# A two-layer decoder trunk: straight-line layers, heads and quads; the gates and the first two dense tiles computed k by k; the next layer's first weight tiles loaded and split before the layer ends

## The chip, the cores and the metric

The kernel runs on one core of a Trainium2 chip. The metric is the device time of one execution in microseconds, as the median of several executions. The kernel before took 756.22 us (three runs, 754.1 to 756.46). TensorE is called PE here, VectorE DVE, ScalarE ACT, GpSimd POOL and SyncE SP; SP issues all the DMAs.

## The reference

The trunk has two layers over 272 tokens (16 meta tokens and 256 of the sequence) of width 1024. Cut to what matters:

```python
for l in range(2):
    x = rmsnorm(h, norm_mix[l])
    q, k, v, ig, fg, g_m, cx, cb, cc, g_c = split(x @ w_in[l])       # 56 tiles of 128 columns, and 8 gate columns
    hm = headnorm(mlstm(q, k, v, ig + b, log_sigmoid(fg + b)))        # 4 heads, stabilised by a running maximum
    y = sigmoid(g_m) * hm + sigmoid(g_c) * (cb * conv3(cc * cx))
    h = h + y @ w_out[l]                                              # 8 tiles
    t = rmsnorm(h, norm_ffn[l])
    top group of 4 by t @ w_group; top 2 of its 4 experts by t @ w_router; weights w
    h = h + sum over the chosen experts e of w_e * (silu(t @ w_gate[e]) * (t @ w_up[e])) @ w_down[e]
return rmsnorm(h, norm_final)[16:]
```

## The kernel before, in words

The residual h lies transposed in SBUF, as 8 blocks k of 128 features by 272 tokens (`h_t`). Weights come from HBM in tiles of 128 x 1024 float32 (512 KB). For dense tiles, ACT makes the float16 high part (`hi_dense`, L485) and DVE the low part (`lo_dense`, L692), and PE adds three float16 products for each of 8 blocks k: 24 matmuls of 272 columns (`dense`, L1082 to L1084). Each dense tile accumulates in one of two PSUM banks (tile number modulo 2), so tile i cannot start before tile i-2 has been read out.

A layer runs in these stages.

- **Norm.** ACT squares h (L494), PE averages the squares over the features (`mean_square`, L1077), ACT makes the reciprocal root with Ln and Exp (`rms`, L499 and L501). DVE scales each block (`norm`, L704), ACT makes its high part (L506), DVE its low part (L701). Two of DVE's weight splits, for tiles 0 and 1, stand inside and behind this loop.
- **Gates.** PE multiplies the 8 blocks with the gate columns (three matmuls each, target `misc`). Then PE does dense tile 0 (q) and tile 1 (k). From the gates, DVE and ACT compute the running sum and maximum (L783 to L802). In DVE's program order the split of tile 2 and the read-out of tile 0 (L818) stand behind that chain.
- **Heads.** Four heads of 14 dense tiles, numbered in a head as q, k, v0, v1, gm0, gm1 and so on. In head 0, PE does the tile v0, then `decay_arguments` (L1096 to L1107), then the tile v1.
- **Output projection** (8 tiles) and **router**: DVE's chain of small operations L919 to L976, then `fill_slots` and the gather of the tokens.
- **Experts.** 16 experts in four quads. Each quad loads 16 gate-and-up tiles and 8 down tiles, computes (L1341, L1209), and adds into h (`combine`, L1135; DVE L1065). If an expert has more than 64 tokens, the four quads are run again in a further round; the number of rounds is known only on the chip.

Layers, heads and quads are hardware loops (`Fori`) on every engine, with `If` blocks for what only the first head or the last quad does. All semaphore targets are computed from loop registers, and `rounds_before` reads the count of rounds from SBUF into a register. SP's queue holds, in order: the first 7 dense tiles of a layer (behind a wait for the last down product of the layer before, L383), the others each behind a split that frees its buffer, and the expert tiles. The first instruction of a layer on DVE is L762, which copies the layer's parameters.

Of the kernel before, what the change touches and what calls it, by code (L numbers as in the profile page):

```python
# [35 lines left out]
P = 128  # L36
# [68 lines left out]
OPEN = 1  # L105

# [19 lines left out]
def ring_use(l, use, slot):  # L126

    return l * ((DENSE - slot + RING - 1) // RING) + use


def build(nc, h_in, params, norm_final, dense_w, moe_w, out):
    with ExitStack() as ctx:
# [23 lines left out]
        prm = sb("prm", [P, C_ALL])  # L156
# [105 lines left out]
        prm_loaded = sem("prm_loaded")  # L262
        consts = sem("consts")
# [90 lines left out]

        def y_ps(p, dh):
            return num[:, dh, :] if p == 0 else acc[dh][:, :]

        def rounds_before(eng, l):

            if eng is not nc.vector:  # L360
                eng.wait_ge(rounds_ready, OPEN + l)
            return eng.value_load(rounds_at[0:1, bass.ds(l, 1)], min_val=0, max_val=DEPTH * ROUNDS)
# [7 lines left out]
        NORM_CONST = 2  # L370


        @block.sync
        def _(sp):
# [4 lines left out]
            sp.dma_start(fin_gain[:, :], norm_final).then_inc(prm_loaded, 16)  # L379

            def load_dense(l, n, slot):

                sp.wait_ge(lo_done, l * DENSE + n + 1)  # L383
                sp.dma_start(raw[:, slot, :], dense_w[l, n]).then_inc(raw_landed[slot], 16)

            def load_gu(l, q, qd, p, tiles=range(GU_TILES)):

                for i in tiles:

                    sp.wait_ge(gu_done, (qd * 2 + p) * KP + i // 2 + 1)  # L390
                    sp.dma_start(gu_slot(p, i), moe_w[l, (q * 2 + p) * PER_PAIR + i]).then_inc(gu_landed[p][i], 16)

            def load_down(l, q, qd, p):
                for i in range(2 * FT):

                    sp.wait_ge(down_split, (qd * 2 + p) * DOWN + i + 1)
# [3 lines left out]
            def load_quad(l, q, qd):  # L400

                load_gu(l, q, qd, 0, range(GU_TILES // 2))
                load_down(l, q, qd, 0)
                load_gu(l, q, qd, 0, range(GU_TILES // 2, GU_TILES))
                load_gu(l, q, qd, 1)
                load_down(l, q, qd, 1)

            with sp.Fori(0, DEPTH) as l:
                first = rounds_before(sp, l)
                for n in range(RING):  # L410
                    if n == 0:

                        sp.wait_ge(down_done, 2 * FT + first * QUADS * 2 * FT)
                    load_dense(l, n, n)
                with sp.Fori(0, HEADS) as h:
                    for i in range(PER_HEAD):
                        load_dense(l, RING + h * PER_HEAD + i, i % RING)

                    with sp.If(h == 0):
                        load_gu(l, 0, first * QUADS, 0)  # L420
                    with sp.If(h == 1):
                        load_gu(l, 0, first * QUADS, 1)
                    with sp.If(h == 2):
                        load_down(l, 0, first * QUADS, 0)
                load_dense(l, DENSE - 1, (DENSE - 1) % RING)

                sp.wait_ge(lo_done, RING + (l + 1) * DENSE)
                load_down(l, 0, first * QUADS, 1)
                with sp.Fori(1, QUADS) as q:
                    load_quad(l, q, first * QUADS + q)  # L430
                last = rounds_before(sp, l + 1)
                with sp.If(last > first + 1):
                    with sp.Fori(first + 1, last) as rd:
                        with sp.Fori(0, QUADS) as q:
                            load_quad(l, q, rd * QUADS + q)
# [8 lines left out]
        def _(pool):  # L444
# [24 lines left out]
            with pool.Fori(0, DEPTH) as l:  # L469
                with pool.Fori(0, HEADS) as h:  # L470
# [959 lines left out]
```

## Time and profile before

| | |
|---|---|
| median of 3 runs | 756.22 us (754.1 to 756.46) |
| span of the profiled execution | 758.1 us, 15458 instructions |
| PE busy | 699.8 us, 92% of the span |
| PE weight loads | 494.5 us, 65% |
| DVE busy | 459.7 us, 61% |
| ACT busy | 336.8 us, 44% |
| DMA | 170.71 MB, mean 225 GB/s |

The span runs from the first to the last instruction of one execution under the profiler; it is the profiled execution's only time in the page. A busy share is the time in which an engine had an operation in it. PE's operations are pipelined, so that for PE the distance between two starts tells more than the duration of one. Times in timelines count from the start of the span; layer 0 ends near 377.6 us.

### The profile page before, as it was taken

Reading aid. Unit: us, or ns where it says so; the run is one execution under the profiler, and the core shown is the slowest. Engines: PE = TensorE matmul, PEld = TensorE weight load, DVE = VectorE, ACT = ScalarE, POOL = GpSimd, SP = SyncE. Lnnn points to the kernel's source line nnn. Section 1 sums busy time; section 2 is a strip of 40 time slices with the busy share of each in tenths; the row PEclk is TensorE's granted clock in tenths of the full one; section 3 lists DMA queues with packets and bytes.
Section 4 is the critical chain, followed back from the end, with each engine's and each line's share of the span. In section 5 each row is a group of like instructions: output and inputs, shape, how many; then the busy total and the mean of one; then the engine's idle time right before and its main releaser. Section 6 shows DMA issues by size and latency. Waiting matters only on the chain.

```text
span 758.1 us, 15458 instructions
## 1 busy us (share of the span) xinstructions
PE 699.8 (92%) x5248; PEld 494.5 (65%) x5249; DVE 459.7 (61%) x858; ACT 336.8 (44%) x580; POOL 11.9 (2%) x30
## 2 busy tenths in 40 slices
PE   5999999999995999999759999999999959999985
PEld 3688888888785464554436888888887844544633
DVE  6736657474653666766474474765747366766754
ACT  5544344453415472553535444434445054544633
POOL 1000000000000000000000000000000000000000
PEclk9899999999998899999988999999999969999998
DMA  7444939486302399995513387493933306999921
GB/s 284 152 140 162 392 104 382 179 277 221 111 21 92 120 412 409 409 410 236 190 62 133 120 312 295 159 394 106 318 129 112 112 1 259 408 410 410 409 100 56
DMA packets 48133, 170.71 MB, mean 225 GB/s; under 512 B 5472, under 2 KB 6496, under 8 KB 48096
## 3 DMA queue, kind: packets, MB, share of 16 engines
q1 hardware_dynamic: 48096, 170.26, 59.9%
q8 instruction: 18, 0.29, 0.1%
q14 instruction: 19, 0.16, 0.1%
HBM read 169.19 MB, written 1.05 MB: 225 GB/s over the span
## 4 chain that ended last, share of the span: by engine, by line
issue 81%; PE 14%; DVE 2%; ACT 1%; POOL 1%; POOLq 0%; DVEq 0%; ACTq 0%
PE acc L1341 7%; PE num L1135 2%; PE num L1209 1%; PE acc L1209 1%; PE b_s L1169 1%; DVE raw L729 1%; PE b_t L1169 1%; ACT norm_buf L562 1%; PE misc L1077 0%; PE num L1197 0%; DVE norm_buf L704 0%; DVE h_t L1065 0%; PE acc L1315 0%; PE misc L1191 0%; PE misc L1315 0%
## 5 line engine op out<-in xcount | busy, mean ns | idle before, releaser
L1082 PE MATMUL acc<-x_parts,w_hi 128*128 128x272 f16 x896 | 252.3, 282 | 2.4 <-DVE norm_buf L818 2.4
L1083 PE MATMUL acc<-x_parts,w_hi 128*128 128x272 f16 x896 | 252.0, 281 | 0.0
L1084 PE MATMUL acc<-x_parts,w_lo 128*128 128x272 f16 x896 | 251.9, 281 | 0.0
L692 DVE SCALAR_TENSOR_TENSOR w_lo<-raw,w_hi 128x1024 f16<-128x1024 f32 x128 | 154.6, 1218 | 35.3 <-ACT w_hi L485 35.3
L485 ACT ACTIVATE w_hi<-raw 128x1024 f16<-128x1024 f32 x128 | 130.1, 1054 | 37.8 <-DMA raw<-dense_w 26.6
L1341 PE MATMUL acc<-m_raw,x_parts 128*64 128x512 f32 x512 | 113.4, 595 | 2.0 <-issue 1.9
L1082 PEld LDWEIGHTS acc<-x_parts,w_hi 128*128 128x128 f16 x896 | 89.0, 99 | 24.2 <-DVE w_lo L692 4.4
L1084 PEld LDWEIGHTS acc<-x_parts,w_lo 128*128 128x128 f16 x896 | 88.4, 99 | 16.9
L1083 PEld LDWEIGHTS acc<-x_parts,w_hi 128*128 128x128 f16 x896 | 88.4, 99 | 16.4 <-issue 0.2
L1341 PEld LDWEIGHTS acc<-m_raw,x_parts 128*64 128x64 f32 x512 | 40.7, 137 | 64.0 <-issue 64.0
L729 DVE SCALAR_TENSOR_TENSOR raw<-raw,norm_buf 128x1024 f16<-128x1024 f32 x32 | 37.8, 1222 | 5.2 <-ACT norm_buf L562 5.2
L1065 DVE TENSOR_TENSOR h_t<-num,h_t 128x272 f32<-128x272 f32 x64 | 26.8, 439 | 19.3 <-PE num L1135 18.5
L544 ACT ACTIVATE v_flat<-num,stat 128x256 f32<-128x256 f32 x24 | 9.6, 471 | 63.7 <-DVE stat L879 63.7
L729 DVE SCALAR_TENSOR_TENSOR w_lo<-m_raw,w_hi 128x1024 f16<-128x1024 f32 x32 | 37.0, 1218 | 0.8 <-ACT w_hi L562 0.8
L1082 PE MATMUL acc<-y_hi,w_hi 128*128 128x272 f16 x128 | 35.7, 279 | 1.1 <-ACT sig_c L554 1.1
L839 DVE SCALAR_TENSOR_TENSOR u<-acc,scratch 128x272 f32<-128x272 f32 x16 | 7.0, 438 | 47.8 <-PE acc L1084 47.8
L1083 PE MATMUL acc<-y_lo,w_hi 128*128 128x272 f16 x128 | 35.7, 279 | 0.0
L1084 PE MATMUL acc<-y_hi,w_lo 128*128 128x272 f16 x128 | 35.7, 279 | 0.0
L1135 PE MATMUL num<-v_flat,y_hi 128*128 128x272 f16 x128 | 31.0, 280 | 2.9 <-DVE y_lo L1059 2.4
L632 ACT ACTIVATE sig_m<-acc 128x256 f32<-128x256 f32 x16 | 6.1, 384 | 61.1 <-PE acc L1341 61.1
L562 ACT ACTIVATE norm_buf<-raw 128x1024 f16<-128x1024 f32 x32 | 31.9, 1047 | 0.0
L562 ACT ACTIVATE w_hi<-m_raw 128x1024 f16<-128x1024 f32 x32 | 31.1, 1051 | 0.7 <-issue 0.7
(253 smaller groups left out, 873.8 us busy)
## 6 DMA issues: line engine op xcount, KB each, us to landing
m_raw<-moe_w SPq DMA_DIRECT2D x160, 512.0 KB, 10.0
raw<-dense_w SPq DMA_DIRECT2D x128, 512.0 KB, 4.4
raw<-moe_w SPq DMA_DIRECT2D x32, 512.0 KB, 15.0
h_t<-h_in SPq DMA_DIRECT2D x4, 272.0 KB, 3.7
out_t<-norm_buf SPq DMA_DIRECT2D x8, 128.0 KB, 2.1
prm_all<-params SPq DMA_DIRECT2D x1, 293.0 KB, 3.9
fin_gain<-norm_final SPq DMA_DIRECT2D x1, 4.0 KB, 4.7
```

Source lines behind the costliest of these rows:

```text
L485: act.activation(w_hi[:, slot, :], raw[:, slot, :], ACT.Copy, scale=W_SCALE).then_inc(hi_done, 1)
L562: act.activation(down_hi[p][:, i, :], down_slot(p, i), ACT.Copy, scale=W_SCALE)\
L692: dve.scalar_tensor_tensor(w_lo[:, slot, :], raw[:, slot, :], W_SCALE, w_hi[:, slot, :], ALU.mult, ALU.subtract).then_inc(lo_done, 1)
L729: dve.scalar_tensor_tensor(down_lo[p][:, i, :], down_slot(p, i), W_SCALE, down_hi[p][:, i, :], ALU.mult, ALU.subtract).then_inc(down_split, 1)
L1065: dve.tensor_tensor(h_t[:, m, :], num[:, (m + 2) % 3, 0:T], h_t[:, m, :], ALU.add)\
L1082: pe.matmul(dst, hi, rhi, start=first, stop=False)
L1083: pe.matmul(dst, hi, rlo, start=False, stop=False)
L1084: return pe.matmul(dst, lo, rhi, start=False, stop=last)
L1135: mm = pe.matmul(num[:, (m + 2) % 3, 0:T], part[:, p, m * P:(m + 1) * P], back[:, p, :], start=(p == 0 and part is ys_hi), stop=(p == 1 an ...
L1169: mm = pe.matmul(bank[:, k % 2 * 4 * SLOTS:(k % 2 + 1) * 4 * SLOTS], part[:, t, k * P:(k + 1) * P], pick[:, t, :], start=(i == 0), stop=(i ...
L1209: mm = pe.matmul(y_ps(p, dh)[rows, :], hid_part[:, p, f, rows], w[p][:, f * 2 + e, dh * 512:(dh + 1) * 512], start=(f == 0 and part == 0), ...
L1341: mm = pe.matmul(acc[p][e * SLOTS:(e + 1) * SLOTS, :], xg[:, k, at:at + SLOTS], gu_slot(p, kp * 2 + e)[:, k % 2 * 512:(k % 2 + 1) * 512], ...
```

## The change

- Layers, heads and quads are unrolled into straight-line code on every engine; loop registers become constants. Semaphores need no opening counts, so 12 of 13 small memsets at the start go. The run-time loads of the round count (`rounds_before`) go from the main path. A new check stands at the end of each layer, on SP, ACT, DVE and PE: wait for `rounds_ready`, read two counts, and enter a separate, fully serial path `spill_rounds` only if an expert had more than 64 tokens. With these inputs that path is not entered: the trace of the kernel before holds one round per layer.
- PE takes the gates and the dense tiles 0 and 1 together, block by block: for each k, three gate matmuls and then three for each of the two tiles. It waits for the splits of both tiles ahead of the first block. The splits of tiles 0 and 1 leave `norm`. For layer 0 they stand ahead of `rms` and `norm`; for layer 1 tile 0's stand inside the last quad, and tile 1's behind it. The split of tile 2 on DVE moves into the wait for the logarithm of the gates.
- The raw buffers are numbered anew (tile n lies in slot (n+6) % 7), so that SP can issue the next layer's tiles 0 to 4 at the end of the last quad's loads, each as soon as its buffer is free; tiles 5 and 6 follow behind the check of the rounds.
- The gate weights of layer 1 are split in the last quad (`split_gates`), the router's are scaled in head 1 (`scale_router`), and the copy L762 goes. `norm_final` is loaded later and waited for at the end. `fill_slots` loses its third operation (L747).

The core of the diff:

```diff
-            with sp.Fori(0, DEPTH) as l:
-                first = rounds_before(sp, l)
-                for n in range(RING):
-                    if n == 0:
-                        sp.wait_ge(down_done, 2 * FT + first * QUADS * 2 * FT)
-                    load_dense(l, n, n)
...
+            for l in range(DEPTH):
...
+                if l + 1 < DEPTH:
+                    for n in range(RING - 2):
+                        load_dense(l + 1, n)
+                sp.wait_ge(rounds_ready, OPEN + l + 1)
+                first = rounds_at_value(sp, l)
+                last = rounds_at_value(sp, l + 1)
+                with sp.If(last > first):
+                    spill_loads(l, first, last)
+                if l + 1 < DEPTH:
+                    spill_over(sp, last)
+                    for n in range(RING - 2, RING):
+                        load_dense(l + 1, n)
...
@@ ACT
+            hi_dense(0, 0)
+            hi_dense(0, 1)
+            for l in range(DEPTH):
                 rms(l)
                 norm_hi(l)
+                hi_dense(l, 2)
...
+                        if p == 0 and q + 1 == QUADS and l + 1 < DEPTH:
+                            hi_dense(l + 1, 0)
...
+                act.preload_act_table_set("natural_log_exp_and_others")
+                if l + 1 < DEPTH:
+                    hi_dense(l + 1, 1)
+                for k in range(KT):
+                    act.wait_ge(h_added, ((l + 1) * QUADS - 1) * KT + k + 1)
+                    act.activation(norm_buf[:, k, :], h_t[:, k, :], ACT.Square).then_inc(sq_ready, 1)
+                act.wait_ge(rounds_ready, OPEN + l + 1)
+                first, last = rounds_at_value(act, l), rounds_at_value(act, l + 1)
+                with act.If(last > first):
+                    spill_rounds(l, first, last)
...
@@ DVE
+            split_gates(0)
+            lo_dense(0, 0)
+            lo_dense(0, 1)
+            for l in range(DEPTH):
+                norm(l, prm(l, C_MIX, C_MIX + KT), l)
                 dve.wait_ge(gates_ready, l + 1)
...
                 dve.scalar_tensor_tensor(f_abs, f_gate, -1.0, f_gate, ALU.mult, ALU.max)\
                    .then_inc(f_abs_ready, 1)
+                lo_dense(l, 2)
                 dve.wait_ge(f_log_ready, l + 1)
...
+                        if p == 0 and q + 1 == QUADS and l + 1 < DEPTH:
+                            lo_dense(l + 1, 0)
...
+                if l + 1 < DEPTH:
+                    lo_dense(l + 1, 1)
+                dve.wait_ge(h_added, (l + 1) * QUADS * KT)
+                dve.wait_ge(rounds_ready, OPEN + l + 1)
+                first, last = rounds_at_value(dve, l), rounds_at_value(dve, l + 1)
+                with dve.If(last > first):
+                    spill_rounds(l, first, last)
...
@@ PE
-            with pe.Fori(0, DEPTH) as l:
-                pe.wait_ge(prep_done, (l + 1) * PREP)
+            for l in range(DEPTH):
+                pe.wait_ge(prep_done, l * PREP + PREP - 1)
                 pe.wait_ge(rstd_ready, l + 1)
+                pe.wait_ge(lo_done, l * DENSE + 2)
                 for k in range(KT):
                     pe.wait_ge(x_lo_ready, l * KT + k + 1)
-                    mm = three(misc[0:GROWS, 0:T], gate_hi[:, k, :], gate_lo[:, k, :], x_hi[:, k, :], x_lo[:, k, :],
-                               k == 0, k == KT - 1)
-                mm.then_inc(gates_ready, 1)
-                with pe.Fori(0, HEADS) as h:
+                    gates = three(misc[0:GROWS, 0:T], gate_hi[:, k, :], gate_lo[:, k, :], x_hi[:, k, :], x_lo[:, k, :],
+                                  k == 0, k == KT - 1)
+                    if k == KT - 1:
+                        gates.then_inc(gates_ready, 1)
+                    for n in range(2):
+                        mm = dense_step(n, k, x_hi, x_lo)
+                        if k == KT - 1:
+                            mm.then_inc(tiles_done, 1)
+                for h in range(HEADS):
```

## Rows read from the trace of the kernel before

**Rows 1.** The page: busy time of each engine, and the granted clock in 40 slices.

```profile
PE 699.8 (92%) x5248; PEld 494.5 (65%) x5249; DVE 459.7 (61%) x858; ACT 336.8 (44%) x580; POOL 11.9 (2%) x30
...
PEclk9899999999998899999988999999999969999998
```

**Rows 2.** Waits of PE: line, releaser, us in total, times, longest.

```profile
PE misc L1297 <- DVE sel L969: 12.6, 2, 6.3
PE misc L1082 <- DVE x_parts L701: 12.4, 9, 6.7
...
PE acc L1341 <- issue: 1.9, 6, 0.3
```

**Rows 3.** Timeline of DVE, 375 to 399 us: start, duration, operation, idle before.

```profile
375.90 0.44 DVE L1065 TENSOR_TENSOR h_t<-num,h_t 128x272 f32<-128x272 f32 x1 [0.48 <-PE num L1135]
381.65 0.32 DVE L762 TENSOR_SCALAR prm<-prm_all 128x293 f32 x1 [5.32 <-issue]
...
382.75 0.91 DVE L704 SCALAR_TENSOR_TENSOR norm_buf<-h_t,prm,v_flat 128x272 f32<-128x272 f32 x2
...
391.55 0.48 DVE L783 TENSOR_SCALAR sig_m<-misc,prm 4x272 f32<-4x272 f32 x1
...
393.98 0.43 DVE L791 SCALAR_TENSOR_TENSOR sig_c<-sig_m,sig_c 4x272 f32<-4x272 f32 x1 [0.96 <-ACT sig_c L590]
...
396.76 1.21 DVE L692 SCALAR_TENSOR_TENSOR w_lo<-raw,w_hi 128x1024 f16<-128x1024 f32 x1
398.00 0.44 DVE L818 TENSOR_SCALAR norm_buf<-acc 128x272 f32<-128x272 f32 x1
```

**Rows 4.** Timeline of ACT, 367 to 379 us.

```profile
367.61 1.08 ACT L647 ACTIVATE y_hi<-acc 128x512 f16<-128x512 f32 x2 [2.06 <-PE acc L1209]
...
370.50 1.12 ACT L494 ACTIVATE norm_buf<-h_t 128x272 f32<-128x272 f32 x3 [0.15 <-DVE h_t L1065]
...
378.15 0.43 ACT L501 ACTIVATE v_flat<-v_flat 128x272 f32<-128x272 f32 x1
```

**Rows 5.** Timeline of PE, 384 to 409 us.

```profile
384.24 0.41 PE L1082 MATMUL misc<-x_parts,gate_hi 128*36 128x272 f16 x1 [6.66 <-DVE x_parts L701]
...
398.62 0.29 PE L1082 MATMUL acc<-x_parts,w_hi 128*128 128x272 f16 x1 [1.87 <-DVE norm_buf L818]
...
408.07 0.43 PE L1082 MATMUL acc<-x_parts,w_hi 128*128 128x272 f16 x1
408.30 0.43 PE L1083 MATMUL acc<-x_parts,w_hi 128*128 128x272 f16 x1
```

**Rows 6.** Stretches: from:to, length, busy us and count per engine, PEclk, DMA.

```profile
13.30:15.60 2.30, 1.57 (x9) 0.64 (x9) 2.30 (x7) 1.55 (x3) 0.00 (x0) 1.00 1.02 417
...
27.70:30.50 2.80, 2.79 (x25) 2.38 (x26) 2.77 (x8) 2.60 (x3) 0.00 (x0) 1.00 0.55 187
...
244.00:251.10 7.10, 4.77 (x25) 3.05 (x23) 6.69 (x16) 3.13 (x6) 0.00 (x0) 0.50 0.00 0
377.60:380.80 3.20, 0.00 (x0) 0.00 (x0) 0.00 (x0) 0.95 (x3) 0.00 (x0) 1.00 0.50 202
380.90:387.60 6.70, 3.16 (x12) 1.17 (x12) 5.79 (x17) 2.97 (x6) 0.00 (x0) 0.50 0.02 5
```

**Rows 7.** Timeline of PE at the turn from quad 0 to quad 1.

```profile
284.32 0.28 PE L1135 MATMUL num<-v_flat,y_lo 128*128 128x272 f16 x1
284.92 0.65 PE L1341 MATMUL acc<-m_raw,x_parts 128*64 128x512 f32 x2 [0.32 <-issue]
```

**Rows 8.** Timelines of SP, ACT and DVE in the first 13 us.

```profile
4.99 22.61 SPq L384 DMA_DIRECT2D raw<-dense_w  x10
...
9.64 1.06 ACT L485 ACTIVATE w_hi<-raw 128x1024 f16<-128x1024 f32 x1 [1.87 <-DMA raw<-dense_w]
10.85 0.49 ACT L499 ACTIVATE v_flat<-misc,eps 128x272 f32<-128x272 f32 x1 [0.15 <-PE misc L1077]
...
11.83 0.91 DVE L704 SCALAR_TENSOR_TENSOR norm_buf<-h_t,prm,v_flat 128x272 f32<-128x272 f32 x2 [2.50 <-ACT v_flat L501]
```

More of the change, by code:

```diff
@@ L105 @@
 OPEN = 1
+SPILL = 32
+SPILL_MS = [range(0, 3), range(3, 6), range(6, KT)]
+SPILL_TILES = GU_TILES * 2 + 2 * 2 * FT
 class Chain:
@@ L576, in _ @@
             act.wait_ge(consts, NORM_CONST)
             act.wait_ge(padded, 1)
-            with act.Fori(0, DEPTH) as l:
-                first = rounds_before(act, l)
-                squares(l, h_added, first * QUADS * KT)
-                hi_dense(l, 0, 0, 0)
+            act.preload_act_table_set("natural_log_exp_and_others")
+            for k in range(KT):
+                act.wait_ge(h_loaded[k * H_PARTS // KT], 16)
+                act.activation(norm_buf[:, k, :], h_t[:, k, :], ACT.Square).then_inc(sq_ready, 1)
@@ L594, in _ @@
                    .then_inc(floor_ready, 1)
-                head(l, 0, first=True)
-                with act.Fori(1, HEADS) as h:
+                for h in range(HEADS):
                     head(l, h)
-                for m in range(KT):
-                    if m + 3 < KT:
-                        n = HEADS * PER_HEAD + m + 3
-                        hi_dense(l, n, n % RING, n // RING)
+                for m in range(3, KT):
+                    hi_dense(l, HEADS * PER_HEAD + m)
                 for side in range(2):
@@ L619, in _ @@
                 act.preload_act_table(ACT.Sigmoid)
-                take_gathered(first * QUADS, 0, early_ps)
-                take_gathered(first * QUADS, 1)
-                last = rounds_before(act, l + 1)
-                with act.Fori(first, last) as rd, act.Fori(0, QUADS) as q:
-                    qd = rd * QUADS + q
+                take_gathered(l, l * QUADS, 0, early_ps)
+                take_gathered(l, l * QUADS, 1)
+                for q in range(QUADS):
+                    qd = l * QUADS + q
                     for p in range(2):
@@ L803, in _ @@
                 g.end()
-                with dve.Fori(0, HEADS) as h:
+                for h in range(HEADS):
                     hd = l * HEADS + h
@@ L1198, in turn_hid, with down_f @@
                                       ident[:, :])
-                mm.then_inc(hid_turned, 1)
+                return mm
+            def turn_hid(qd, p):
+                pe.wait_ge(hid_ready, qd * 2 + p + 1)
+                turn_pair(p).then_inc(hid_turned, 1)
+            def down_f(p, f, hi, lo):
+                for dh in range(2):
+                    for part, (w, hid_part) in enumerate(((hi, hid_hi), (hi, hid_lo), (lo, hid_hi))):
+                        for e in range(2):
+                            rows = slice(e * SLOTS, (e + 1) * SLOTS)
+                            mm = pe.matmul(y_ps(p, dh)[rows, :], hid_part[:, p, f, rows],
+                                           w[:, f * 2 + e, dh * 512:(dh + 1) * 512],
+                                           start=(f == 0 and part == 0), stop=(f == FT - 1 and part == 2),
+                                           skip_group_check=True)
+                return mm
             def down(qd, p):
@@ L1243, in _ @@
+                        if i == V0 and h == 0:
+                            decay_arguments(l)
                         if i == GM0:
```

751 lines of the change are left out of this document (456 added, 295 removed).

## The prediction

> **What bounds the kernel now.** I read the page first. PE is busy for 699.8 of 758.1 us, and its clock digits dip in five places [rows 1]: the start, the two routers and the two layer starts. Then PE's waits: 12.6 us for the router's chain in DVE (two waits of 6.3), 12.4 us for the low parts of the normed blocks (nine waits, the longest 6.7, at the turn from layer 0 to layer 1), and six short ones of 0.3 at L1341 with nothing to wait for [rows 2]. Between these, PE's dense and expert work runs without holes, the turns from head to head included, so that only a handful of places can give anything: the kernel's start, the layer turn, the two layer starts, the two routers and six quad turns. The change leaves the matmuls and their number as they are.
>
> **The layer turn.** DVE's last add of layer 0 ends at 376.34, and its next instruction, L762, starts at 381.65: 5.32 us in which it waits for nothing but its own instruction stream [rows 3]. The reciprocal root was ready at 378.58 [rows 4], and `norm` could begin only at 382.75, 4.2 us later [rows 3]. PE stood still for 6.66 us [rows 5]. In straight-line code the jump back to the layer's first instruction is gone, and so are the copy and four gate operations between 381.65 and 382.75.
>
> What is late next? ACT now splits tile 1 between its table load and the squares. The table would end at 370.0 (the outputs end at 368.69, [rows 4]), the split takes 1.05 (a split is 1.06, [rows 8]), so the squares start at 371.0 instead of 370.50, and the mean squares, which follow each other without slack from there, end 0.5 later. Tile 0's split goes into the 2.06 us that ACT waits ahead of 367.61 [rows 4], its low part into a similar hole on DVE: 0.1 at most. The low part of tile 1 (1.2 us) starts on DVE at 376.9 and ends at 378.1, and the new reads of the round count follow. The root comes at 379.1; `norm` starts at about 379.4 if the reads and the untaken path cost DVE no more than a microsecond. Gain 382.75 - 379.4 = 3.3. Bounds: 4.2 if nothing is late, 1.5 if the reads and the `If` cost 3 us in all. DVE, ACT, PE and SP all pass this check; behind SP's wait only tiles 5 and 6 of the next layer are queued, needed tens of microseconds later. At the end of the kernel ACT has 0.8 us between its last square and its Ln for the same check: I add 0.2 (0 to 2).
>
> **Quad turns.** At each of the six turns PE starts the next matmul 0.60 us after the last one of `combine`, where the starts of the tile before lie 0.12 apart, with "issue" as the only reason [rows 2, 7]. Some of the 0.48 is the first float32 weight load, which stays. I take 0.3 each: -1.8 (bounds 0 and -2.9).
>
> **Router.** DVE's chain loses L747, 0.17 us, in each layer; the reads of the round count there stand beside other waits: -0.3 for both (0 to -0.5).
>
> **The start.** SP issues the first dense tile at 4.99 [rows 8]; without register work it can come up to 1.9 us sooner, but the DMA engines were already nearly full. ACT got tile 0 at 9.64. It must now split tile 1 too before Ln, which had started at 10.85, and DVE must make both low parts before `norm`, which had started at 11.83 [rows 8]. Tile 1 lands somewhat over a microsecond behind tile 0 (an estimate: 512 KB at the 417 GB/s of [rows 6]); with up to a microsecond gained on both, its high part ends at 10.6 to 11.9 and its low part 1.2 later. `norm` thus starts at 11.8 to 13.1. I take +0.7 (bounds -0.3 and +1.3).
>
> **The layer starts (twice).** Count from the start N of `norm` in layer 1, 382.75. Before, DVE reached the gates (L783) at N + 8.8, and two weight splits of 1.15 each stood in that time. PE started tile v0 at N + 15.87 [rows 5], waiting for the read-out L818, which stood behind the gates' chain and the split of tile 2 [rows 3]. So the k-outer order doesn't remove what ends last: tile v0 still waits for the gates' chain. It moves 48 matmuls ahead of it.
>
> Now the blocks come every 0.76 us (0.50 and 0.43 for L704 and L701, less their overlap) from N + 1.49, and each takes PE nine matmuls, 1.04 us at the full clock. PE is the slower: the gates' last product starts at N + 1.49 + 7 x 1.04 and is ready at N + 9.3, 0.5 later than before. The chain then has no split of 1.2 us ahead of L818; the split that it gets instead fills the 0.96 us wait for the logarithm [rows 3] and pushes it by 0.2. Tile v0 starts at N + 15.4: -0.5. If the clock is at its lower level for part of the nine-matmul stretch, the gates come up to 1.7 later: +1.2. PE stands idle for about 2.5 us ahead of the first block in both layers, where it stood idle for 2.5 and 6.7, and such a pause may or may not cost the clock (rival B). I take +0.3 per layer, +0.6 in all (-1.0 to +2.4).
>
> The price is behind it. PE is through with both tiles at N + 9.9 and has nothing until N + 15.4: 5.5 us idle, where there were 0.5 and 1.9. In the rows, a pause of 6.66 us brought the granted clock from full to half (1.2 GHz) before PE resumed, and it stayed there until 387.6, though PE had worked since 384.24; behind the router's pause it stayed half from 244.0 to 251.1 [rows 6]. A pause of 5.5 us is close to these. Tile v0 then runs at half clock: matmuls start 0.23 apart [rows 5] and not 0.116 (24 in 2.8 us, [rows 6]), so it takes 5.5 us and not 2.8. It used to run at full clock in both layers and it is PE work on the path, as everything behind it is. I take 2.15 of the 2.7 for each layer, since the clock may come back inside the tile: +4.3. Bounds: 0 if the clock holds; +3.5 per layer if the matmuls of `decay_arguments` behind it, and v1, get a longer half-clock stretch than they had.
>
> The Trainium skill (TensorE: Matmul & The Clock Gate, HAM oscillation — how this bites in real kernels) says of such pauses in front of matmul bursts that the array is throttled again and the next burst starts cold. By it the bound of 0 for tile v0 falls away, and with 2.7 for each layer the sum would be +1.5 and not +0.4; the trace's pauses of 6.3 and 6.7 us agree, and none of 5.5 is there to read.
>
> **Sum** against the profiled span: -3.3 + 0.2 - 1.8 - 0.3 + 0.7 + 0.6 + 4.3 = +0.4. The span of 758.1 is 1.9 above the median of the timed runs; I carry the difference over: 756.2 + 0.4 = 756.6 us. A difference under 0.3%, 2.3 us, is what a measurement of this kernel can't tell from none.
>
> **The rivals.**
> A, the clock holds or returns at once: the two terms of 4.3 and 0.6 become about 0 and -1.0, the sum is -5.5 and the time 750.7; with only one layer spared, 753.7. For it: in layer 0 a pause of 2.5 us ended at 13.3, and the work behind it ran at full clock until 15.6 [rows 6]. Against it: every pause above 6 us ended at half clock.
> B, slower: half clock already in the nine-matmul stretch. Then the gates come late by 1.7 in both layers, v0 runs fully at half clock, and `decay_arguments` and v1 with it: +2.4 and +7.0 in place of 0.6 and 4.3, sum +4.9, 761.1 us. It decides once the pause before the first block is enough for the clock to fall in both layers. For it: in layer 1 the clock fell at 380.9, 3.3 us into the pause [rows 6], and the new pause there is 2.5. Against it: in layer 0 a pause of that length left the full clock standing for 2.3 us of work [rows 6], and that work was thinner than the new one, three matmuls to a block and not nine.
> C, the turn's gain doesn't come: the jump over the unused path costs DVE what the loop's jump did. DVE sits some 3.3 us longer: sum +3.7, 759.9 us. For it: the 5.32 us stand on nothing but the instruction stream. Against: PE's and ACT's turns cost 0.3 to 0.5 us, and the code jumped over is short against a layer's.
> The Trainium skill (Runtime: NRT & Kernel Launch, Instruction fetch mechanics) has taken branches whose target lies outside the two loaded pages wait for a fetch, and straight code fetched ahead. By it the long jump costs and the short one mostly doesn't, which is the forecast; only if a page ends inside the unused path is it C. No row here shows a page's end.
> **How the numbers follow.** The forecast (the gains at turn and quads eaten by v0 at half clock) 0.47, with its own range 753.5 to 759; A 0.29; B 0.13; C 0.11. A tenth of the forecast's weight lies on either side of the 0.3% limits, more of it above; A's lies below the lower limit except where one layer alone is spared. Faster 0.32, same 0.43, slower 0.25. The range reaches to A's full value and to C: 750.3 to 760.8.
>
> **What would show it.** In the changed profile: DVE's wait of 5.3 us before `norm` gone, and `norm` of layer 1 starting within 1 us of ACT's Exp (right), or several us of "issue" there (C). A PE wait of 5 to 6 us on L818 ahead of tile v0 in each layer, and the granted clock at 0.5 in v0; the clock at 1.00 there is A. L783 at N + 9.3, or N + 11 with half clock (B). At the quad turns, starts 0.3 apart and not 0.6. The prediction is wrong if PE's wait ahead of v0 is short, which would mean that the gates' chain wasn't what v0 waited for, or if PE shows new waits with "issue" in the dense or expert stretches, where nothing is priced.

## The result

The changed kernel takes 767.1 us, the median of four runs (765.0 to 767.2), beside 756.3 us for the kernel before on the same chip (754.1 to 759.0): a ratio of 1.013 with the interval [1.0099, 1.016]. Six more runs on another chip had a median of 765.7 us (761.0 to 768.5) and a ratio of 1.010 [1.006, 1.014]. It is slower by 1.0 to 1.3%, where 756.6 us and a range up to 760.8 were forecast. All medians and ratios here leave out the one execution in the slow state, 994.4 us in experiment 3.

The page of the changed kernel, for comparison with [rows 1]: the span, the busy times and the clock slices.

```profile
span 763.3 us, 12917 instructions
...
PE 701.6 (92%) x5248; PEld 490.0 (64%) x5248; DVE 457.2 (60%) x835; ACT 337.0 (44%) x579; POOL 11.9 (2%) x30
...
PEclk9899999999999899999976999999999979999999
```

PE does the same 5248 matmuls. There are 2541 fewer instructions, and the clock row dips deeper and longer just behind the middle, at the start of layer 1. The profiled span is 5.2 us longer than before. The medians lie 10.8 us apart. The profiled execution of the changed kernel is the fastest of its four (765.0), and the span of before, 758.1, lies above the median of its four times. So what follows accounts for 5.2 us; the other 5.6 us stand in no trace, and their cause is not shown.

PE's waits in the changed kernel: line, releaser, us in total, times, longest.

```profile
PE misc L1553 <- DVE sel L1155: 12.6, 2, 6.3
PE acc L1263 <- DVE norm_buf L1008: 10.8, 2, 5.4
PE misc L1263 <- DVE x_parts L814: 9.4, 2, 5.9
```

Against [rows 2], the router's wait is unchanged, the wait for the low parts fell only from 12.4 to 9.4, the six waits of 0.3 at the quad turns are gone, and a wait of 5.4 us has come twice: ahead of tile v0 in each layer. That one was forecast. It replaces waits of 0.5 and 1.9.

Now the landmarks, each the start of one instruction in the two traces. Several of before stand in [rows 3], [rows 5] and [rows 8]; the others are read from the same kind of timeline.

| landmark, us | before | after | later by |
|---|---|---|---|
| `norm` of layer 0 | 11.83 | 12.45 | +0.62 |
| DVE reads the gates (before L783, after L972) | 20.63 | 23.36 | +2.73 |
| PE starts tile v0 | 27.71 | 29.50 | +1.79 |
| PE's first ranking matmul in the router | 243.67 | 246.85 | +3.18 |
| last group of mean squares of layer 0 | 375.70 | 377.52 | +1.82 |
| `norm` of layer 1 | 382.75 | 380.94 | -1.81 |
| first gate matmul of layer 1 | 384.24 | 385.33 | +1.09 |
| DVE reads the gates | 391.55 | 397.35 | +5.80 |
| PE starts tile v0 | 398.62 | 403.50 | +4.88 |
| PE's first ranking matmul in the router | 616.13 | 623.12 | +6.99 |
| last group of mean squares of layer 1 | 748.70 | 753.43 | +4.73 |
| end of the span | 758.1 | 763.3 | +5.2 |

From the ranking matmuls to the last mean squares, which holds the quads, 1.36 and 2.26 are given back. The turn gives DVE 3.63 (from +1.82 to -1.81). Of this 2.90 is gone again by PE's first gate matmul, and by the time DVE reads the gates another 4.71 is lost. Three places have to be explained: why PE is late after a `norm` that is early, why the gates take so long in both layers, and what the pause ahead of v0 costs.

**The turn.** DVE around it, 377 to 384 us, for comparison with [rows 3]: start, duration, operation, idle before.

```profile
377.72 0.44 DVE L909 TENSOR_TENSOR h_t<-num,h_t 128x272 f32<-128x272 f32 x1 [0.48 <-PE num L1319]
378.08 1.22 DVE L784 SCALAR_TENSOR_TENSOR w_lo<-raw,w_hi 128x1024 f16<-128x1024 f32 x1
380.94 0.92 DVE L817 SCALAR_TENSOR_TENSOR norm_buf<-h_t,prm_all,v_flat 128x272 f32<-128x272 f32 x2 [1.64 <-ACT v_flat L545]
381.94 0.44 DVE L814 TENSOR_TENSOR x_parts<-norm_buf,x_parts 128x272 f16<-128x272 f32 x1
```

The 5.32 us of "issue" are gone. DVE waits 1.64 us, for ACT's root, and the split of tile 1 stands ahead of it as forecast. The first low part ends at 382.38. PE should start right there. Its timeline instead:

```profile
377.52 1.89 PE L1258 MATMUL misc<-norm_buf,mean 128*128 128x272 f32 x6
385.33 0.39 PE L1263 MATMUL misc<-x_parts,gate_hi 128*36 128x272 f16 x1 [5.92 <-DVE x_parts L814]
385.50 0.43 PE L1264 MATMUL misc<-x_parts,gate_hi 128*36 128x272 f16 x1
385.73 0.43 PE L1265 MATMUL misc<-x_parts,gate_lo 128*36 128x272 f16 x1
386.10 0.41 PE L1263 MATMUL acc<-x_parts,w_hi 128*128 128x272 f16 x1
```

The row names the low part as releaser, because that semaphore came last. But it had been there for 2.95 us. What held PE shows only in the view of one line, L1608, the branch around `spill_rounds` on PE's sequencer: count, duration min/median/max in ns, first and last start.

```profile
L1608 PEldq COMPARE_BRANCH  x2: 347/2568/4789, 380.2 to 756.0; - x2
```

The view of a window around each of the two gives 4.79 us to the first and 0.35 to the second. So the branch taken at 380.2 us lasts until 385.0, and the same branch at the end of layer 1 takes 0.35. Also here the matmuls start 0.23 us apart: the clock is at half, which it wasn't in layer 0.

**The gates.** PE in the nine-matmul stretch of layer 0, at full clock, and then the weight loads of the same stretch.

```profile
17.78 0.29 PE L1263 MATMUL misc<-x_parts,gate_hi 128*36 128x272 f16 x1
17.90 0.28 PE L1264 MATMUL misc<-x_parts,gate_hi 128*36 128x272 f16 x1
18.02 0.28 PE L1265 MATMUL misc<-x_parts,gate_lo 128*36 128x272 f16 x1
18.23 0.29 PE L1263 MATMUL acc<-x_parts,w_hi 128*128 128x272 f16 x1
...
18.82 0.28 PE L1265 MATMUL acc<-x_parts,w_lo 128*128 128x272 f16 x1
19.03 0.29 PE L1263 MATMUL misc<-x_parts,gate_hi 128*36 128x272 f16 x1
```

```profile
18.23 0.10 PEld L1263 LDWEIGHTS acc<-x_parts,w_hi 128*128 128x128 f16 x1 [0.22 <-issue]
18.24 0.10 PEld L1264 LDWEIGHTS acc<-x_parts,w_hi 128*128 128x128 f16 x1
...
18.71 0.10 PEld L1265 LDWEIGHTS acc<-x_parts,w_lo 128*128 128x128 f16 x1
19.03 0.09 PEld L1263 LDWEIGHTS misc<-x_parts,gate_hi 128*36 128x36 f16 x1 [0.22 <-issue]
```

A block takes 1.25 us (17.78 to 19.03) and not 1.04. Within one kind of weights the starts are 0.12 apart. At each change between the gates' 36 columns and the tiles' 128, 18.02 to 18.23 and 18.82 to 19.03, they are 0.21 apart, and the weight load isn't done under the matmul ahead of it. Over seven blocks this is 8.76 us (14.03 to 22.79) where 7.28 was reckoned.

**Stretches** of the changed kernel, for comparison with [rows 6]: from:to, length, busy us and count of PE, PEld, DVE, ACT, POOL, granted clock, DMA share, GB/s.

```profile
14.00:23.90 9.90, 9.87 (x72) 5.75 (x72) 5.43 (x15) 3.52 (x7) 0.00 (x0) 1.00 0.39 156
26.50:32.90 6.40, 3.40 (x16) 2.28 (x17) 6.19 (x16) 3.87 (x5) 0.00 (x0) 0.50 0.29 84
381.60:391.40 9.80, 6.07 (x25) 2.89 (x26) 5.72 (x15) 4.24 (x9) 0.00 (x0) 0.50 0.09 33
401.80:408.40 6.60, 4.90 (x22) 3.33 (x23) 6.11 (x13) 4.32 (x5) 0.00 (x0) 0.50 0.28 81
```

The clock falls inside the pause ahead of v0 in both layers, and v0 runs at the lower level: 4.47 us in layer 0 (29.50 to 33.97) and 5.19 in layer 1 (403.50 to 408.69), where it took 2.79 before. In layer 1 it was already at half for 9.8 us, over the pause at the turn and most of the first three of the eight blocks.

DVE's wait for the gates in layer 1, and what follows up to v0's release:

```profile
397.35 0.49 DVE L972 TENSOR_SCALAR sig_m<-misc,prm_all 4x272 f32<-4x272 f32 x1 [9.80 <-PE misc L1265]
...
398.86 1.23 DVE L784 SCALAR_TENSOR_TENSOR w_lo<-raw,w_hi 128x1024 f16<-128x1024 f32 x1
400.12 0.43 DVE L981 SCALAR_TENSOR_TENSOR sig_c<-sig_m,sig_c 4x272 f32<-4x272 f32 x1
...
403.00 0.44 DVE L1008 TENSOR_SCALAR norm_buf<-acc 128x272 f32<-128x272 f32 x1
403.36 0.51 DVE L829 COPY scratch<-sig_c 4x272 f32<-4x272 f32 x3
```

From L972 to v0 it is 6.15 us, the same in both layers. Whatever delays the gates delays v0 by as much.

Two stretches of the kernel before belong beside this: behind the pause of 2.5 us in layer 0, and in the router of layer 1.

```profile
15.70:22.40 6.70, 5.67 (x24) 2.75 (x25) 6.20 (x12) 2.97 (x7) 0.00 (x0) 0.50 0.42 142
613.10:626.50 13.40, 8.04 (x45) 5.44 (x46) 11.74 (x44) 8.09 (x14) 0.00 (x0) 0.50 0.00 1
```

In the kernel before the clock thus fell to half while PE was doing the gates of layer 0, right where the stretch shown in [rows 6] ends. In the changed kernel it stayed at full there.

### The profile page after: what moved, and what is told of

It reads as the page before. It is cut to its first block, busy times and chain, and to the rows that moved or that the text cites. A ratio compares the mean times of both kernels' runs of the same rounds, so it can differ in the third digit from the quotient of the medians.

```text
span 763.3 us, 12917 instructions
## 1 busy us (share of the span) xinstructions
PE 701.6 (92%) x5248; PEld 490.0 (64%) x5248; DVE 457.2 (60%) x835; ACT 337.0 (44%) x579; POOL 11.9 (2%) x30
## 4 chain that ended last, share of the span: by engine, by line
PE 80%; DVE 9%; issue 7%; ACT 3%; DMA 1%; SPq 0%; POOL 0%; POOLq 0%; ACTq 0%; DVEq 0%
PE acc L1263 15%; PE acc L1421 15%; PE acc L1264 14%; PE acc L1265 14%; PE num L1319 3%; PE num L1520 3%; PE num L1405 3%; DVE raw L839 2%; PE acc L1405 2%; PE b_s L1348 1%; PE b_t L1348 1%; ACT norm_buf L603 1%; PE b_s L1511 1%; DMA raw<-dense_w 1%; PE num L1392 1%
## 5 line engine op out<-in xcount | busy, mean ns | idle before, releaser
L1263 PE MATMUL acc<-x_parts,w_hi 128*128 128x272 f16 x896 | 254.5, 284 | 10.8 <-DVE norm_buf L1008 10.8
L1421 PEld LDWEIGHTS acc<-m_raw,x_parts 128*64 128x64 f32 x512 | 35.4, 137 | 66.8 <-issue 66.6
```

Source lines behind the costliest of these rows:

```text
L1263: pe.matmul(dst, hi, rhi, start=first, stop=False)
L1421: mm = pe.matmul(acc[p][e * SLOTS:(e + 1) * SLOTS, :], xg[:, k, at:at + SLOTS], gu_slot(p, kp * 2 + e)[:, k % 2 * 512:(k % 2 + 1) * 512], ...
```

## The experiments

N is the start of `norm` in a layer. The kernel before had 25 runs beside the first four experiments, from 756.1 to 762.7 with a median of 759.1: single times of it are worth little, and the ratios stand on many runs.

**1. PE without its jump.** In PE's part of the program:

```diff
-                with pe.If(last > first):
-                    spill_rounds(l, first, last)
```

> The changed kernel, with PE's `If` and its further-round path left out; PE still waits for rounds_ready and reads both counts. Left out of the computation: PE's part of a further round, which these inputs never enter. Theory J (PE pays for jumping over its own unused path at the layer turn): PE's first gate matmul of layer 1 starts within 0.3 us of the first low part (at 382.4 in the changed kernel, where it started at 385.3); the turn gives back 2.9 us, and up to 1.5 more if the clock is then less long at half level; time 762.5 to 764.5. Rival W (the late start is the wait and the two reads of the round count, or a wait behind them): no change, 767.

Measured: 760.8 us (ten runs, 756.4 to 765.0), ratio 1.003 [0.999, 1.006]. In layer 1 the first gate matmul comes at N + 1.58 (N + 4.39 with the jump). The jump costs 2.8 us there. DVE reads the gates at N + 12.25 and not at N + 16.41: the other 1.35 us are a shorter stretch at half clock. The ratios put 5 to 8 us between the two kernels, with wide intervals, and the median is below the 762.5 to 764.5 expected; only the 4.2 us in layer 1 are seen in a trace. This profile's own time is high, 764.9, and its span (763.2) equals the changed kernel's: the gates of layer 0 ran at half clock too and were read at N + 13.69 rather than N + 10.91, and from v0 to the last mean squares of layer 0 it took 352.0 us and not 348.0.

**2. A short path behind the same branch.** PE's path is cut to one gather in a loop:

```diff
                 with pe.If(last > first):
-                    spill_rounds(l, first, last)
+                    with pe.Fori(first, last) as rd:
+                        spill_wait(pe, rd, 5)
+                        gather_k(spill_ps[0], 0).then_inc(spill_step, 1)
```

> The changed kernel, with PE's further-round path cut to one gather block (about ten instructions) inside the same `If`. Left out: nearly all of PE's part of a further round, which these inputs never enter. Theory J1 (what costs is that the jump lands far away, some 400 instructions on, in code that isn't loaded yet): as without the jump, 762.5 to 764.5, first gate matmul within 0.5 us of its low part. J2 (any taken jump costs the same, whatever its distance): as the changed kernel, 767, 2.9 us late.

Measured: 763.5 us (758.1 to 764.8), ratio 1.003 [1.000, 1.006]. The branch:

```profile
L1608 PEldq COMPARE_BRANCH  x2: 207/220/232, 385.8 to 754.9; - x2
```

The branch by itself takes 0.23 us and PE starts at N + 1.58, as with no branch. So it is the code jumped over, not the reads or the comparison. Still no gain on before: the gates come at N + 12.4 in layer 0 and N + 12.3 in layer 1, at half clock for a part. Here too the way from v0 to the last mean squares of layer 0 is 4.0 us longer than in the changed kernel's profile; 1.7 of it lie behind the router, where the clock falls once more in the last `combine` (starts 0.23 us apart from 377.56 on).

**3. The gates first.** The jump stays; the eight gate blocks go ahead of the tiles:

```diff
-                    if k == KT - 1:
-                        gates.then_inc(gates_ready, 1)
-                    for n in range(2):
+                gates.then_inc(gates_ready, 1)
+                for n in range(2):
+                    for k in range(KT):
                         mm = dense_step(n, k, x_hi, x_lo)
-                        if k == KT - 1:
-                            mm.then_inc(tiles_done, 1)
+                    mm.then_inc(tiles_done, 1)
```

> The changed kernel with PE's order at the layer start undone: the gates for all 8 blocks, then tile 0, then tile 1; everything else as changed. Theory G (what v0 waits for is the gates' chain, and k-outer delays the gates): the last gate product follows the last low part, N + 6.6, so that L972 starts near N + 7.2 and tile v0 near N + 13.3 instead of N + 17.1 and N + 22.6; PE's pause ahead of v0 falls from 5.4 to under 1 us and the clock is full in v0. Gain per layer 3.8 for the gates plus 1.5 to 2.7 for the clock, in layer 1 more: together 9 to 13 us, time 754 to 758. Rival: if v0 waits for something else (tile 1's matmuls or the read-out itself), the gain is under 3 us.

Measured: 750.4 us (three runs, 749.7 to 751.4), ratio 0.989 [0.983, 0.994], a larger gain than the 754 to 758 us expected. DVE reads the gates at N + 7.64 and N + 9.21, v0 starts at N + 13.78 and N + 15.36 and takes 2.79 us in both layers. The branch is as long as ever:

```profile
L1607 PEldq COMPARE_BRANCH  x2: 428/2542/4656, 375.7 to 741.8; - x2
```

The first of the two records is the long one. One edit of order turns 1% slower into 1% faster. The two tiles that used to stand between the gate blocks now fill the time of DVE's chain; the wait ahead of v0 all but vanishes, and the clock stays up.

**4. The pause filled.** 42 further matmuls into a bank that is free, between tile 1 and v0, in the order of the change:

```diff
+                for j in range(42):
+                    pe.matmul(b_t[:, 0:T], w_hi[:, 1, 0:P], x_hi[:, j % KT, :], start=True, stop=True,
+                              skip_group_check=True)
```

> The changed kernel with 42 extra matmuls of 272 columns, whose product is never read, between tile 1 and tile v0 of each layer: 4.9 us at the full clock, inside the pause of 5.4. Theory P (the pause costs the clock, and with it v0 and what follows): granted clock 1.0 in v0, v0 in 2.8 us; gain 2 to 3 us per layer, time 761 to 764. Rival: the clock falls for `decay_arguments` all the same and the half-clock stretch only moves behind v0; gain under 1.5 us, 765.5 to 767.

Measured: 763.5 us (761.3 to 765.2), ratio 1.006 [1.004, 1.008]. PE at the start of v0 in layer 0:

```profile
25.45 5.03 PE L1483 MATMUL b_t<-x_parts,w_hi 128*128 128x272 f16 x42
31.00 0.29 PE L1263 MATMUL acc<-x_parts,w_hi 128*128 128x272 f16 x1 [0.52 <-DVE norm_buf L1008]
31.13 0.28 PE L1264 MATMUL acc<-x_parts,w_hi 128*128 128x272 f16 x1
```

v0 starts no earlier and now runs in 2.79 us in both layers, and the way from v0 to the router is 1.7 and 2.3 us shorter than in the changed kernel, so that the half-clock stretch has not moved behind v0. This isolates the price of v0's start at half clock: 1.7 us in layer 0 and 2.4 in layer 1 of the changed kernel's profile, 3 to 5 us by the ratios (1.006 beside 1.010 and 1.013; its interval overlaps that of the former and lies below that of the latter).

**5. Gates first and the short path,** edits 2 and 3 together.

> Gates first and PE's further-round path cut to about ten instructions, both in one kernel. Left out: nearly all of PE's part of a further round, which these inputs never enter. If the two causes are separate (the jump's late start, and the gates behind k-outer), the gains add up: against gates first alone (750.9), layer 1's first gate matmul 2.7 us sooner, at N + 1.58; the chain at N + 7.6 and v0 at N + 13.8 in both layers; time 747.5 to 748.5, 0.985 to 0.987 of before. Rival: the pause that the late start makes was covered by the gates' chain; gain under 1 us, 750 to 751.

Measured: 748.0 us (747.1 to 749.6), ratio 0.986 [0.983, 0.989]. The gates are read at N + 7.22 and v0 starts at N + 13.37 in both layers; PE's wait ahead of v0:

```profile
PE acc L1263 <- DVE norm_buf L1008: 1.0, 2, 0.5
```

With the gates first the jump costs another 2.0 us in layer 1 (the gates at N + 9.21 against N + 7.22), less than in the changed order. PE starts its 24 gate matmuls 2.7 us late and makes up 0.7 of it: from the first start to the last they take 4.6 us, and 5.3 in experiment 5, where they follow the blocks as these arrive. In the k-outer order 66 stand between the jump and the chain.

**6 and 7. How far the jump goes.** Gates first; PE's path of some 206 matmuls shortened to 58 (its gather and the turning of the slots), and to 142 (without the last combine and the mean squares).

> Gates first, and PE's further-round path cut behind the gather and the turning of the slots: 58 matmuls of some 200 are left. Left out: the rest of PE's part of a further round, which these inputs never enter. Theory J1 (distance) with a threshold in code blocks: the whole path costs 2.8 us, ten instructions nothing; at 58 matmuls either nothing (the target lies in code already loaded) or the whole 2.8, and not something in between. Rival L (the cost grows with the length jumped over): 0.8 us, first gate matmul at N + 2.4.

Measured: 749.2 us, ratio 0.986 [0.983, 0.989]; first gate matmul at N + 1.58.

```profile
L1581 PEldq COMPARE_BRANCH  x2: 243/290/337, 376.7 to 741.0; - x2
```

> Gates first, and PE's further-round path with its gather, slots, gate-and-up, turn and down parts: 142 of some 206 matmuls. Left out: the combine and the mean squares of PE's part of a further round, never entered. PE's branch at the layer turn took 4.7 us with the whole path, 0.29 with 58 matmuls and 0.22 with five. J1 (the target lies in code that isn't loaded): either about 0.3 us or about 4.7, nothing between, and the first gate matmul at N + 1.6 or N + 4.3; the limit then lies above or below 142. L (grows with length): some 3 us.

Measured: 749.4 us, ratio 0.988 [0.983, 0.992]; first gate matmul at N + 1.59.

```profile
L1596 PEldq COMPARE_BRANCH  x1: 373/373/373, 374.4 to 374.4; - x1
L1596 PEldq COMPARE_BRANCH  x1: 3335/3335/3335, 738.7 to 738.7; - x1
```

At the layer turn the branch takes 0.24 us over 58 matmuls, 0.37 over 142 and 4.7 over 206, and only over 206 is the first gate matmul late. So at this place nothing lay between free and full, as expected, and the limit is above 142. But length alone doesn't set the price. At the kernel's end the branch over 142 takes 3.3 us, and the one over 206 takes 0.35 in the changed kernel. In experiment 4, which has the same path and 42 more matmuls in each layer, it is long in both places:

```profile
L1611 PEldq COMPARE_BRANCH  x1: 4707/4707/4707, 380.9 to 380.9; - x1
L1611 PEldq COMPARE_BRANCH  x1: 3726/3726/3726, 753.4 to 753.4; - x1
```

Where the code lies must count too; how was not tested. At the kernel's end the long record delays nothing seen here: PE has no further matmul, and DVE's last `norm` starts 2.99 us behind the last group of mean squares in experiment 4 as in the changed kernel.

**8. Wide gates.** The changed order, the short path, and the gates' weights taken 128 columns wide (the further columns meet nothing that is read):

```diff
-                    gates = three(misc[0:GROWS, 0:T], gate_hi[:, k, :], gate_lo[:, k, :], x_hi[:, k, :], x_lo[:, k, :],
+                    gates = three(misc[:, 0:T], gate_hi_all[:, k * GROWS:k * GROWS + P],
+                                  gate_lo_all[:, k * GROWS:k * GROWS + P], x_hi[:, k, :], x_lo[:, k, :],
```

> The changed k-outer order with the short path, and the gates' stationary block taken 128 columns wide instead of 36 (the further columns are neighbouring weights or zeros, and their products are never read). Left out: nearly all of PE's part of a further round, never entered. Theory S (PE loses 0.1 us at every switch between the 36-column and the 128-column stationary block, twice in each of 8 blocks, 1.6 us per layer): the nine matmuls of a block take 1.04 to 1.06 us at the full clock and not 1.256; the chain comes at N + 9.3 where the clock is full. Rival B (the loss comes from changing the accumulation bank between misc and the two acc banks): still 1.25 us per block.

Measured: 761.7 us (759.8 to 763.5), ratio 1.003 [1.001, 1.005]. PE inside the stretch in layer 0, over two changes between gates and tiles:

```profile
20.11 0.28 PE L1264 MATMUL misc<-x_parts,gate_hi 128*128 128x272 f16 x1
...
20.34 0.28 PE L1266 MATMUL misc<-x_parts,gate_lo 128*128 128x272 f16 x1
20.45 0.28 PE L1264 MATMUL acc<-x_parts,w_hi 128*128 128x272 f16 x1
...
21.03 0.28 PE L1266 MATMUL acc<-x_parts,w_lo 128*128 128x272 f16 x1
21.15 0.28 PE L1264 MATMUL misc<-x_parts,gate_hi 128*128 128x272 f16 x1
```

The starts are 0.12 us apart throughout, and a block takes 1.04 us. The extra 0.21 per block was the change of width. The rival of the expectation, the change of the accumulation bank, is out: the banks change here as before. The gates of layer 1 come at N + 9.42, close to the N + 9.3 of the forecast; those of layer 0 at N + 12.02, because the clock was at half from 14.4 to 19.7.

**9. The split of tile 2 behind the chain.** Experiment 5 with `lo_dense(l, 2)` moved back to where it stood before:

```diff
-                lo_dense(l, 2)
...
-                        if i != CB0 and nxt > 2:
+                        if i != CB0:
```

> Gates first with the short path, and the split of tile 2 on DVE put back behind the gates' chain, ahead of the read-out of tile 0. Left out: nearly all of PE's part of a further round, never entered. Theory D (v0 waits for DVE's chain and what stands in it): DVE waits 0.96 for the logarithm again and the split of 1.2 stands ahead of the read-out, so v0 starts 1.0 to 1.1 later in each layer, at N + 14.8; time 2 us above gates first with the short path, 749.5 to 750.5. Rival: v0 then waits for tile 1's matmuls on PE, which end near N + 12.9 either way; under 0.5 us.

Measured: 751.6 us (748.5 to 752.6), ratio 0.989 [0.986, 0.992]. v0 at N + 14.18 in both layers, 0.81 later than in experiment 5 (N + 14.8 was expected). The early split in the hole of DVE's chain is a real gain of the change, of 0.8 us a layer. The two medians lie 3.6 us apart, more than twice 0.8. In the two profiles `norm` of layer 0 starts at 13.36 and 11.99, which the split of tile 2 has no part in.

**10. Gates first, again,** with nothing left out, the same kernel as experiment 3 on another chip.

> Gates first with the whole further-round path, as in the earlier run: nothing left out. To put an interval on the version that keeps all of the computation: 0.988 to 0.990 of before. Theory: 2.5 to 3 us above the short path's 748.0 (the branch), so 750.5 to 751; rival: the branch's 4.7 us are mostly covered by PE's wait for the first low part, 748.5.

Measured: 751.8 us (749.1 to 752.5), ratio 0.990 [0.987, 0.993]. First gate matmul of layer 1 at N + 4.31, gates read at N + 8.80, v0 at N + 14.95. The idea that the jump would be fully covered here and the time equal experiment 5's fell. This version computes everything and is faster than both kernels.

**11. The changed kernel again.**

> The changed kernel once more, nothing left out. Its first timing stood against four runs of the kernel before (754.1 to 759.0), while 25 runs beside the first experiments spread from 756.1 to 762.7. Theory N (the changed kernel is 6 to 8 us slower, and part of the first 10.8 was four low runs of before): 764 to 767, ratio 1.007 to 1.010. Rival: 1.013 again. Every run's time should move by some 2 us with where the clock's steps fall in the layer starts; in the trace, tile v0 starts at N + 17.05 to N + 19.9 in layer 0 and the branch takes 4.7 to 4.8 us at the layer turn.

Measured: 765.7 us, ratio 1.010 [1.006, 1.014]. The order of the gates is thus worth about 15 us between this kernel and number 10, and the rest of the change a gain of about 8 on the kernel before.

## Why the prediction missed

Its steps, against the profiled spans:

| step | forecast | measured |
|---|---|---|
| layer turn, up to `norm` | -3.3 | -3.63 |
| check at the kernel's end | +0.2 | +0.47 |
| from the ranking matmuls to the last mean squares (quad turns, router) | -2.1 | -3.62 |
| start | +0.7 | +0.62 |
| v0's start, counted from N, both layers | +0.6 | +1.17 and +6.69 |
| v0 at half clock, both layers | +4.3 | +1.68 and +2.40 |
| between v0 and the router, both layers | 0 | -0.58 |
| sum | +0.4 | +5.2 |

**What held.** DVE's 5.3 us of "issue" are gone with the loop; that its jump back was their cause is argued, as no run isolates it. `norm` of layer 1 starts 0.04 us after ACT's root ends (380.90). At a quad turn the next matmul now starts 0.21 us behind the last of `combine`, where it was 0.60 [rows 7]; the forecast had said 0.3. The row of 3.62 is three things. The turns themselves give 2.2 for 1.8. The router, from the first ranking matmul to the first expert matmul, gives 1.9 for 0.3 (11.26 to 10.60 us and 11.79 to 10.55), so this term was under-sized: in layer 0 PE's wait of 0.73 for `gate_q` is gone, and in layer 1 the clock was at half until 626.5 before, 10.4 us behind the first ranking matmul, and until 630.2 in the changed kernel, 7.1 us behind it. The last quads lose 0.5 up to the mean squares; the forecast had counted this loss in the turn. The start is right to 0.1.

The chain from the gates' reading to v0 was to take 6.1 and takes 6.15. The pause ahead of v0 (5.4 us for a forecast 5.5) does drop the clock, and v0 at half clock costs 4.1 in all for 4.3. The number 4.3 is in part luck: it took 2.15 for each layer, and the two layers measured 1.68 and 2.40. Experiment 4, which fills the pause and gets full clock in v0, shows that the pause is what does it. The Trainium skill (TensorE: Matmul & The Clock Gate, HAM oscillation — how this bites in real kernels) says that a burst behind such a pause starts cold; these two pauses agree. Rival A, that the clock holds, is out.

**The step that failed** is v0's start in layer 1, forecast at N + 15.4 and measured at N + 22.56. Nearly all of it is in the reading of the gates, N + 9.3 forecast and N + 16.41 measured, and those 7.1 us have three parts:

- 2.90 us: the first gate matmul at N + 4.39 and not N + 1.49, behind PE's branch. The prediction had this cause, rival C, but on DVE alone. It wrote that PE passes the same check, and put no price on it. What spoke against C in the text, that the code jumped over is short against a layer's, is refuted for PE by experiments 1, 2, 6 and 7: at the layer turn PE's serial path of some 206 matmuls is long enough, and one of 142 isn't. DVE and ACT came over the check at no visible cost, so C as the prediction priced it did not happen. The Trainium skill (Runtime: NRT & Kernel Launch, Instruction fetch mechanics) has a taken branch wait for a fetch when its target lies beyond the code already loaded. The branches at the layer turn over 58, 142 and 206 matmuls (0.24, 0.37 and 4.7 us) agree with it, but no run shows where the loaded code ends.
- 2.70 us: the seven blocks took 11.46 us (385.33 to 396.79) and 8.76 in layer 0; the rest is half clock, rival B, in this layer. B had priced it at 1.7, too little, and had tied it to the pause of 2.5; here PE stood for 5.92 us. Experiments 1 and 2 have it in both layers and experiment 8 in layer 0 alone, behind pauses of 3.1 to 3.7 us, so the jump isn't needed for it. Against B the prediction had read that layer 0's pause of 2.5 us left the clock at full until 15.6. The same trace shows it at half from 15.7 to 22.4, inside the gates, so this argument did not hold. That the changed kernel was spared it in layer 0 is luck: of the six profiles with the k-outer order, four have half clock there.
- 1.48 us: 7 blocks at 1.25 and not at 1.04. The prediction multiplied a spacing read inside one width of weights. It is paid in layer 0 too, where it makes up most of the gates' 1.6 us beyond N + 9.3, and experiment 8 shows its cause, the change of the weights' width.

All three are delays of the gates, and they reach v0 in full, which the prediction had seen ("tile v0 still waits for the gates' chain"). It had the structure right and drew no conclusion from it: with the k-outer order, everything that happens to 66 matmuls happens to the chain that sets v0, while with the gates first only 24 stand ahead of it. The runs put the difference between the two orders at some 15 us.

The range ended at 760.8, below even B's own 761.1, and each rival was priced as taking the place of a term. The changed kernel had C's mechanism, B in one layer and the wider blocks together, all on the same wait, and there they add up.

**What stays open.** Why the same branch takes 4.79 us at the end of layer 0 and 0.35 at the end of layer 1, and 3.7 there in experiment 4. Where between 142 and 206 matmuls the cost at the layer turn begins. What decides whether the clock falls in layer 0's nine-matmul stretch, in some profiles and not in others behind pauses of like length. Where the 5.6 us between the medians lie that the two profiles don't show. How the gain of 8 us that is left divides between straight-line code and the early splits; experiment 9 gives the split of tile 2 alone 0.8 us a layer. A shorter PE path that still holds all of the further rounds' work was not tried.

## What to carry to other kernels

Put first on the in-order engine whatever feeds the longest chain on another engine, and leave the independent work to cover that chain; interleaving both for an even load makes the chain wait for all of it, and leaves a pause behind in which the clock falls. A branch around code that never runs can cost microseconds when the code is long, by engine and by place in the program, and what it costs the kernel is set by what is queued behind it. Read its record at each place, keep the code small, or put the branch where the engine has a long wait anyway. When several small delays act on the same wait, price them together.

## What the hardware showed that was not expected

- A change of the stationary's width costs PE 0.09 us each time: 0.21 from start to start between 36 and 128 columns, 0.12 within either, and the load of the new width isn't done under the matmul ahead of it. At half clock it is 0.37 (385.73 to 386.10) for 0.23.
- A taken branch at the layer turn costs PE 0.2 us over a few or 58 matmuls, 0.37 over 142, and 4.7 to 4.8 over some 206. At the kernel's end the record for the same jumps reads otherwise: 3.3 over 142, and over 206 0.35 to 0.43 in four profiles and 3.7 in experiment 4. DVE's and ACT's branches of the same check take 0.07 and 0.05.
- Executions of one kernel differ by up to 1% (before: 754 to 763 us; changed: 761 to 768). Those of the changed kernel with the gates first stay within 0.6% of one another, but there are only three to six of each, and the kernel before, which spreads too, also has its gates first. The profiles with the k-outer order differ in how long the clock stays at half at the layer starts.
- The granted clock also falls some microseconds after such a start, with PE busy throughout: in the changed kernel at 39.9 to 43.1 and 411.9 to 418.6 us (0.50, PE busy for 3.20 of 3.20 and 6.70 of 6.70 us), and before at 36.3 to 39.5 and 404.9 to 411.5.
